# Three pairs of layers merged into one block each, and high parts cast by ScalarE at a stage's opening

**Trace summary.** One profiled execution on the slowest core, in us unless ns is written; L12 is line 12 of the kernel. 1 busy time (PEld: TensorE's weight loads), 2 busy tenths in 40 slices (PEclk: granted clock), 3 DMA queues, 4 the chain that ended last, 5 costly groups with the idle time before them and its releaser, 6 DMA issues. The chain is left out here.

```text
span 3148.8 us, 35652 instructions
## 1 busy us (share of the span) xinstructions
PE 2906.1 (92%) x14270; PEld 2269.2 (72%) x14270; DVE 1055.1 (34%) x1735; ACT 1028.2 (33%) x1461; POOL 1163.1 (37%) x379
## 2 busy tenths in 40 slices
PE   8999999999889988989999899778899989999998
PEld 6887778887689667668878587355687736678876
DVE  2110115997434532341110301556413345431101
ACT  3331232233544314333321321244224444243312
POOL 4444453444363337144444341111232211354442
PEclk9999999999999999999999899888999989999999
DMA  4222132233200223112222123100141111122221
GB/s 154 102 98 94 67 120 80 93 136 132 79 1 26 97 107 125 50 62 99 93 94 104 69 94 149 76 27 14 66 155 68 54 50 41 67 94 93 95 93 65
DMA packets 41571, 266.46 MB, mean 85 GB/s; under 512 B 4208, under 2 KB 5616, under 8 KB 13168
## 3 DMA queue, kind: packets, MB, share of 16 engines
q1 hardware_dynamic: 37856, 256.47, 22.4%
q10 hardware_dynamic: 3600, 8.39, 0.7%
HBM read 248.07 MB, written 16.78 MB: 84 GB/s over the span
## 5 line engine op out<-in xcount | busy, mean ns | idle before, releaser
L207 POOL TENSOR_TENSOR weights_lo<-weights_raw,weights_hi 128x2048 fp32r<-128x2048 f32 x201 | 941.3, 4684 | 1613.1 <-ACT weights_hi L198 1613.1
L228 PE MATMUL psum<-x_hi,weights_hi 128*128 128x512 f32 (+1 forms) x2560 | 1018.3, 398 | 100.1 <-DVE x_lo L331 53.0
L229 PE MATMUL psum<-x_lo,weights_hi 128*128 128x512 f32 (+1 forms) x2560 | 1006.8, 393 | 0.0
L230 PE MATMUL psum<-x_hi,weights_lo 128*128 128x512 f32 (+1 forms) x2560 | 1005.5, 393 | 0.0
L228 PEld LDWEIGHTS psum<-x_hi,weights_hi 128*128 128x128 f32 x2560 | 491.4, 192 | 231.7 <-issue 101.1
L198 ACT ACTIVATE weights_hi<-weights_raw 128x2048 fp32r<-128x2048 f32 x202 | 386.7, 1914 | 818.5 <-PE psum L230 713.3
L230 PEld LDWEIGHTS psum<-x_hi,weights_lo 128*128 128x128 f32 x2560 | 491.4, 192 | 103.1
L229 PEld LDWEIGHTS psum<-x_lo,weights_hi 128*128 128x128 f32 x2560 | 492.0, 192 | 98.1
L377 DVE SCALAR_TENSOR_TENSOR arena<-arena,psum 128x512 f32<-128x512 f32 x66 | 45.4, 687 | 554.4 <-PE psum L230 554.4
L228 PE MATMUL psum<-h_hi,weights_hi 128*128 (+1 forms) x528 | 206.4, 391 | 7.3 <-PEq L342 7.3
L229 PE MATMUL psum<-h_lo,weights_hi 128*128 (+1 forms) x528 | 206.0, 390 | 0.0
(11 more groups left out here) (262 smaller groups left out, 3053.3 us busy)
## 6 DMA issues: line engine op xcount, KB each, us to landing
weights_raw<-in_stream SPq DMA_DIRECT2D x202, 1024.0 KB, 4.8
keep_gates<-arena ACTq DMA_DIRECT2D x24, 256.0 KB, 2.0
arena<-keep_gates SPq DMA_DIRECT2D x3, 2048.0 KB, 8.9
arena<-keep_x SPq DMA_DIRECT2D x3, 2048.0 KB, 7.9
keep_x<-arena SPq DMA_DIRECT2D x2, 2048.0 KB, 12.1
arena<-in_w_k SPq DMA_DIRECT2D x2, 2048.0 KB, 8.4
arena<-in_na_bias SPq DMA_DIRECT2D x1, 3584.0 KB, 12.4
arena<-in_x_t SPq DMA_DIRECT2D x2, 1024.0 KB, 7.9
```

Source lines behind the costliest of these rows:

```text
L207: K.nc.gpsimd.tensor_tensor(K.wlo[:, 1 - slot, :, :], K.raw[:, 1 - slot, :, :], K.whi[:, 1 - slot, :, :].bitcast(F32), ALU.subtract).then_ ...
L228: K.nc.tensor.matmul(out, whi, xhi, start=start, stop=False)
L229: K.nc.tensor.matmul(out, whi, xlo, start=False, stop=False)
L230: return K.nc.tensor.matmul(out, wlo, xhi, start=False, stop=stop)
```

**Timings so far.**

| what | value |
| --- | --- |
| time, median of 3 runs | 3155.65 us |
| profiled execution: time, span | 3150.58 us, 3148.8 us |
| PE busy | 2906.1 us (92%) |
| DVE busy | 1055.1 us (34%) |
| ACT busy | 1028.2 us (33%) |
| POOL busy | 1163.1 us (37%) |
| mean granted TensorE clock | 0.962 |
| weights_lo on POOL (L207) | 201 times, mean 4684 ns |
| weights_hi on ACT (L198) | 202 times, mean 1914 ns |
| weight tile loads (L185) | 1024 KB each, median 4.8 us to landing |
| PE waiting for DVE's x_lo (L331) | 53.0 us in 16 waits, longest 13.7 us |

**Task.**

```python
# block 1, parallel_mixers
y_a = o.reshape(b, l, GDN_VW) @ w_gdn_out
y_c = c @ w_conv_out + b_conv_out
y = sigmoid(g_a) * y_a + sigmoid(g_c) * y_c
m = y @ w_mix_out
x = layer_norm(DN_ALPHA * x + m, ln2_g, ln2_b)
...
# end of block 2, start of block 3
x = x + concatenate([y_ret, y_nsa], axis=-1) @ w_out_2
h = x @ w_in_3
...
# block 3, hybrid_mixer
y_a = neighbourhood_attention_2d(...) @ w_branch_na
y_b = latent_attention(...) @ w_branch_mla
merged = sigmoid(g_a + b_a) * y_a + sigmoid(g_b + b_b) * y_b
m = merged @ w_out_3
x = layer_norm_3(DN_ALPHA_3 * x + m, ln1_g, ln1_b)
```

**Modification.** The stages gdn_out and mix_out, out_2 and in_3, and branches_3 and out_3 become one block each. In the second of each pair, every chunk of the input is split as soon as it has been made (split_ready), into other places of the arena where needed, and TensorE waits for each chunk on y_split. All loads of the merged stage gdn_mix are issued at its start: keep_gates, keep_yc, keep_x and the memory, 7 MB, where gdn_out had 4 MB and mix_out 3 MB. In a stage that opens with a split, VectorE casts the first two chunks (OWN_CASTS) and ScalarE the other six, behind its first weight tile; VectorE makes all subtractions. The first stage of the kernel keeps its casts on VectorE.

```diff
         self.A = place("arena", [P, 56, T], F32, at)
         self.hhi = place("h_hi", [P, FC, T], F32R, at + 8 * T * 4)
         self.hlo = place("h_lo", [P, FC, T], F32R, at + (8 + FC) * T * 4)
+        self.rounded = {u: place(f"rounded_{u}", [P, KC, T], F32R, at + u * T * 4) for u in (12, 24, 32, 36, 44)}
         at += 56 * T * 4
         self.mats = place("mats", [P, len(MATRICES), P], F32, at)
         at += len(MATRICES) * P * 4
...
     tile_loop(pool, name, body)
-def stream_act(K, act, name, evac=None, unroll=False):
+def stream_act(K, act, name, evac=None, unroll=False, first=None):
     def body(t, g, uses, slot, times):
         split_hi(K, act, g + 1, uses + slot, 1 - slot, times)
+        if first and isinstance(t, int) and t == 0:
+            first()
         if evac:
             evac(t, g, slot, times)
     tile_loop(act, name, body, unroll)
...
     return K.nc.tensor.matmul(out, wlo, xhi, start=False, stop=stop)
-def stream_pe(K, pe, name, n=T, t0=0, split=False):
-    xhi, xlo = K.xhi, K.xlo
+def stream_pe(K, pe, name, n=T, t0=0, split=False, x=None, ready="x_split"):
+    xhi, xlo = x or (K.xhi, K.xlo)
     free = [K.s("bank_free_0"), K.s("bank_free_1")]
     done = [K.s("first_done"), K.s("tile_done")]
...
         for j in range(2):
             pe.wait_ge(free[j].sem, free[j].at(t0 - 1))
         for k in range(KC):
-            pe.wait_ge(K.s("x_split").sem, K.s("x_split").at(k + 1))
+            pe.wait_ge(K.s(ready).sem, K.s(ready).at(k + 1))
             for j in range(2):
                 last = three_products(K, K.ps[:, 2 * slot + j, :n], K.whi[:, slot, 8 * j + k, :],
                                       K.wlo[:, slot, 8 * j + k, :], xhi[:, k, :n], xlo[:, k, :n],
...
         split_chunks(self.K, dve, 0)
-def split_chunks(K, dve, unit, n=KC, width=T):
-    s = K.s("x_hi_done")
+def split_ready(K, dve, c, unit, x, ready, n):
+    hi, lo = x
+    done, split = K.s("y_hi_done"), K.s("y_split")
+    dve.wait_ge(ready.sem, ready.at(n))
+    K.nc.vector.tensor_copy(hi[:, c, :], K.A[:, unit, :]).then_inc(done.sem, done.n())
+    dve.wait_ge(done.sem, done.at(c + 1))
+    K.nc.vector.tensor_tensor(lo[:, c, :], K.A[:, unit, :], hi[:, c, :].bitcast(F32), ALU.subtract).then_inc(
+        split.sem, split.n())
+def split_chunks(K, dve, unit, n=KC, width=T, x=None, own=KC):
+    s, other = K.s("x_hi_done"), K.s("x_hi_act")
+    xhi, xlo = x or (K.xhi, K.xlo)
     units = unit if isinstance(unit, list) else [unit + c for c in range(n)]
     for c in range(n + 1):
-        if c < n:
-            K.nc.vector.tensor_copy(K.xhi[:, c, :width], K.A[:, units[c], :width]).then_inc(s.sem, s.n())
+        if c < min(n, own):
+            K.nc.vector.tensor_copy(xhi[:, c, :width], K.A[:, units[c], :width]).then_inc(s.sem, s.n())
         if c == 0:
             continue
         c -= 1
-        dve.wait_ge(s.sem, s.at(c + 1))
-        K.nc.vector.tensor_tensor(K.xlo[:, c, :width], K.A[:, units[c], :width],
-                                  K.xhi[:, c, :width].bitcast(F32), ALU.subtract).then_inc(
+        if c < own:
+            dve.wait_ge(s.sem, s.at(c + 1))
+        else:
+            dve.wait_ge(other.sem, other.at(c - own + 1))
+        K.nc.vector.tensor_tensor(xlo[:, c, :width], K.A[:, units[c], :width],
+                                  xhi[:, c, :width].bitcast(F32), ALU.subtract).then_inc(
             K.s("x_split").sem, K.s("x_split").n())
+def cast_chunks(K, act, unit, own, width=T, x=None):
+    s = K.s("x_hi_act")
+    xhi, xlo = x or (K.xhi, K.xlo)
+    units = unit if isinstance(unit, list) else [unit + c for c in range(KC)]
+    for c in range(own, KC):
+        K.nc.scalar.activation(xhi[:, c, :width], K.A[:, units[c], :width], ACT.Copy).then_inc(s.sem, s.n())
 def phase_ffn_in(K, name, weight=0.5, norm=None):
...
         split_lows(self.K, pool, self.src)
-def phase_stream(K, label, names, pe=None, act=None, dve=None, load=None, load_next=None, pe_last=None, presplit=None, width=T,
+OWN_CASTS = 2
+def phase_stream(K, label, names, pe=None, act=None, dve=None, load=None, load_next=None, pe_last=None, presplit=None, presplit_to=None, width=T,
                  norm=None, stats=None, beside=None):
...
         def _(act_):
             if norm:
                 norm.act(act_)
-            stream_act(K, act_, names, act and (lambda t, g, slot, times: act(act_, t, g, slot)), True)
+            stream_act(K, act_, names, act and (lambda t, g, slot, times: act(act_, t, g, slot)), True,
+                       presplit is not None and (lambda: cast_chunks(K, act_, presplit, OWN_CASTS, width, presplit_to)))
             if beside:
                 beside.act_last(act_)
             if stats:
...
             if beside:
                 beside.dve_start(dve_)
             if presplit is not None:
-                split_chunks(K, dve_, presplit, width=width)
+                split_chunks(K, dve_, presplit, width=width, x=presplit_to, own=OWN_CASTS)
             if norm:
                 norm.dve(dve_)
             if beside:
...
     K.end_block()
-def phase_gdn_out(K):
+def phase_gdn_mix(K):
     nc, s = K.nc, K.s
+    y = K.rounded[36], K.rounded[24]
     def load(sp):
         sp.dma_start(K.A[:, 8:16, :], K.dram["keep_gates"][8:16].rearrange("c p n -> p c n")).then_inc(
             s("reloaded").sem, s("reloaded").n(16))
         sp.dma_start(K.A[:, 16:24, :], K.dram["keep_yc"]).then_inc(s("reloaded").sem, s("reloaded").n(16))
+        sp.dma_start(K.A[:, 0:8, :], K.dram["keep_x"]).then_inc(s("x_back").sem, s("x_back").n(16))
+        sp.dma_start(K.A[:, 48:56, 0:N_MEM], K.dram["mem_t"]).then_inc(s("mem_in").sem, 16)
+    def load_next(sp):
+        sp.wait_ge(s("mem_in").sem, 16)
+    def pe(pe):
+        stream_pe(K, pe, "gdn_out", split=True)
+        stream_pe(K, pe, "mix_out", t0=4, split=True, x=y, ready="y_split")
     def dve(dve, t, g, slot):
         if t == 0:
             dve.wait_ge(s("reloaded").sem, s("reloaded").at(32))
+            dve.wait_ge(s("x_split").sem, s("x_split").at(KC))
+        if t == 4:
+            dve.wait_ge(s("x_back").sem, s("x_back").at(16))
         for j in range(2):
+            wait_bank(K, dve, g, j)
+            if t >= 4:
+                c = 2 * (t - 4) + j
+                nc.vector.scalar_tensor_tensor(K.A[:, c, :], K.A[:, c, :], ALPHA, K.ps[:, 2 * slot + j, :], ALU.mult,
+                                               ALU.add).then_inc(*free_bank(K, j))
+                continue
             c = 2 * t + j
-            wait_bank(K, dve, g, j)
             nc.vector.tensor_tensor(K.A[:, 8 + c, :], K.A[:, 8 + c, :], K.ps[:, 2 * slot + j, :],
                                     ALU.mult).then_inc(*free_bank(K, j))
             dve.wait_ge(s(f"bank_free_{j}").sem, s(f"bank_free_{j}").at(t + 1))
             nc.vector.tensor_tensor(K.A[:, 8 + c, :], K.A[:, 8 + c, :], K.A[:, 16 + c, :], ALU.add).then_inc(
                 s("y_ready").sem, s("y_ready").n())
-    phase_stream(K, "gdn_out", "gdn_out", dve=dve, load=load, presplit=24)
+            split_ready(K, dve, c, 8 + c, y, s("y_ready"), c + 1)
+    phase_stream(K, "gdn_mix", ["gdn_out", "mix_out"], pe=pe, dve=dve, load=load, load_next=load_next, presplit=24, stats=LayerNorm(
+        K, 0, lambda eng, c: eng.wait_ge(s(f"bank_free_{c % 2}").sem, s(f"bank_free_{c % 2}").at(c // 2 + 5)),
+        K.A[:, 32:36, :]))
 def phase_residual(K, label, presplit, reload=True, alpha=ALPHA, stats=True, load_more=None):
...
     K.end_block()
-def phase_branches_3(K):
+def phase_branches_out(K):
     nc, s = K.nc, K.s
     A = K.A
+    y = K.rounded[44], K.rounded[12]
     def pe(pe):
         for t in range(4):
...
                                           K.wlo[:, slot, 4 * m + k, :], K.xhi[:, c, :], K.xlo[:, c, :], k == 0, k == 3)
                 if m in (1, 3):
                     last.then_inc(K.s(("first_done", "tile_done")[m // 2]).sem, 1)
+        pe.wait_ge(s("branch_taken").sem, s("branch_taken").at(12))
+        stream_pe(K, pe, "out_3", split=True, x=y, ready="y_split")
     def dve(dve, t, g, slot):
+        if t == 0:
+            dve.wait_ge(s("x_split").sem, s("x_split").at(KC))
+        if t >= 4:
+            for j in range(2):
+                c = 2 * (t - 4) + j
+                wait_bank(K, dve, g, j)
+                nc.vector.scalar_tensor_tensor(A[:, c, :], A[:, c, :], ALPHA, K.ps[:, 2 * slot + j, :], ALU.mult,
+                                               ALU.add).then_inc(*free_bank(K, j))
+            return
         for m in range(4):
             wait_bank(K, dve, g, m // 2)
             c = 24 + 4 * t + m
...
                 s("branch_taken").sem, s("branch_taken").n())
             if t >= 2:
                 dve.wait_ge(s("branch_taken").sem, s("branch_taken").at(4 * t + m + 1))
-                nc.vector.tensor_tensor(A[:, c - 8, :], A[:, c - 8, :], A[:, c, :], ALU.add)
+                nc.vector.tensor_tensor(A[:, c - 8, :], A[:, c - 8, :], A[:, c, :], ALU.add).then_inc(
```

(42 more changed lines are left out.)

**Predicted.** TensorE was taken to bound these stages, idling only where a stage opens. Terms -9 - 9 - 4.5 - 1.6 + 2 + 9 gave -13.1 us, so 3142 us, range 3132 to 3151.

**Effect.** Run time stayed within half a per cent, down by 0.31%.

The changed kernel takes 3145.38 us, the median of seven runs (3140.68 to 3148.76), against 3155.61 us for the kernel before, also seven runs (3152.74 to 3157.81): 10.2 us less, a ratio of 0.9969 with a 95% interval of 0.9959 to 0.9979. It is faster, as forecast; 13.1 us had been forecast.

The account below looks back on a forecast made before the run.

Parts of the forecast that it names:

- the narrow stage xk: At xk, with chunks 256 wide, the subtraction after the cast still waits for GpSimd: perhaps 2 us lost.
- the opening of xo: At xo's start, ScalarE casts bring little because subtractions still wait for GpSimd: about 0.4 us less.
- the merged pairs: At in_3, mix_out and out_3, merging removes TensorE's idle opening: -9, -9 and -4.5 us.
- the late weight tile: In gdn_out, 7 MB of reloads delay the third weight tile 10.4 us: TensorE stalls 7.5 us, clock loses 1.5, +9 us.
- The casts on ScalarE: At four openings, they bring little since subtractions still wait for GpSimd's 4.6 us: about 0.4 us saved each, -1.6 us.
- The way in which the prediction could have turned out slower: Late tile upsets following tiles, GpSimd-held splits drop the clock: 20 us more, about 3162 us; slower by over 0.2%: 0.04.

**Why the prediction was nearly right, and where it missed.**

The prediction said 3142 us, 13.1 us less; measured were 3145.4 us, 10.2 us less. The main cause of the gain is what it named: the second stage of each merged pair no longer opens with an idle TensorE. With the pairs merged and all casts back on VectorE the kernel took 0.9955 of the time of the kernel before; with the ScalarE casts and no pair merged it took 1.0009. That the sum came this near is in part luck. Stage by stage, the narrow stage xk and the opening of xo came out 6.0 us worse than forecast, and the merged pairs and the late weight tile 2.9 us better.

**The merged pairs (forecast -9, -9 and -4.5 us).** Measured stage by stage: -9.0 us from out_2 to in_3, -9.9 us from gdn_out to mix_out, -5.2 us from branches_3 to out_3. TensorE reads a tile in chunk order and needs the last chunk only after seven, and VectorE is done 1.9 us after the last bank in the simplest pair, out_2 and in_3. In out_3, where VectorE does four operations on every chunk and meets GpSimd, TensorE still waits 2.3 us in three waits, as was expected of it. No run separates what the end of the block cost from what the opening split cost.

**The casts on ScalarE (forecast about -0.4 us at each of four openings).** Right in kind: they save 0.5 us at out_2, 0.3 us at branches_3 and 0.4 us at gdn_out (48.4 us against 48.8, seen where the late weight tile was taken out of the way). Two instructions follow each other in a split, a cast and a subtraction, and both are held up by GpSimd's weights_lo, so whichever meets it loses most of the 4.6 us. The six subtractions took 7.66 us in the changed kernel, and 3.70 us when GpSimd was made to wait until the chunks were split. With that one wait added the kernel fell from a ratio of 0.9969 to 0.9940, and the openings and first tiles of xo and branches_3 from 18.6 and 18.9 to 12.7 and 13.1 us. The Trainium skill's page "SBUF — State Buffer", section "Who interferes with whom", says that a VectorE instruction with two SBUF inputs contends with a GpSimd instruction that reads SBUF, and that the issue order decides which of the two is blocked. The trace agrees on the first, with 7.66 against 3.70 us; on the second it does not everywhere, as the narrow stage shows.

**The narrow stage xk, whose chunks are 256 wide (forecast +2 us): this term was mis-sized, at +5.2 us over xk and xv.** With all casts on VectorE, its sixteen short instructions follow each other without a pause, and GpSimd gave way: its weights_lo took 6.79 us and the splits ran on, those issued after it too. With the casts on ScalarE, VectorE pauses 1.12 us for the first of them, GpSimd starts in that pause, and TensorE waits 3.48 us in the first tile, which takes 6.6 us longer; the later tiles of xk and xv make up 1.4 us of that. With the casts back on VectorE, xk and xv took 48.1 us, as before the change, against 53.2. Behind them, up to xo's start, the changed kernel is 3.0 us faster than the kernel before and 1.4 us faster than with the casts back on VectorE, which leaves a loss of 2.2 or 3.7 us. In both comparisons 1.7 us come from a few matmuls of the attention that run at half clock there (granted clock 0.56 and 0.54) and at full clock in the changed kernel (1.00), so that what xk costs in the end is not shown more closely than this.

**The late weight tile (forecast +9 us: 7.5 us of stall and 1.5 us of clock).** It was +7.7 us: with keep_x and the memory, 3 MB, issued behind two weight tiles, gdn_out took 48.4 us instead of 56.1, and the tile landed after 17.7 us instead of 26.1. The mechanism is as forecast: 7 MB of reloads ahead of the third weight tile, and a wait of TensorE for weights_lo. The stall was smaller, 6.0 us, since the tile came 8.8 us later than in the kernel before (26.1 against 17.3) and not 10.4; the forecast charged each added MB with 3.5 us, and the three cost 2.9 us each. Its own working, 10.4 less 3.2 us of slack, gives 7.2 and not 7.5.

**What was not foreseen**: the opening and first tile of xo, 2.4 us longer in the profiled execution, where about 0.4 us less was forecast. That stretch took 16.2 us in the kernel before and 19.0 us with the pairs merged and all casts back on VectorE, which is the same code there, so this is not shown to be of the change. What differs is where the half clock fell. Before, the twelve matmuls ahead of TensorE's stop ran at half clock (0.43 us from one to the next), and the stop was 0.7 us; in the changed kernel they ran at full clock (0.23 us), the stop was 2.7 us, and about a dozen matmuls behind it ran at half clock. The way in which the prediction could have turned out slower, that the late tile upsets those that follow it, did not occur: the tiles behind it run at 10.88 us each.

**What to carry to other kernels.**

Where a layer follows another on the same engine, splitting its input chunk by chunk as it is made hid the whole opening in two of three pairs and left waits of 2.3 us in the third, since a tile read in chunk order needs the last chunk only at its end; but merging two stages also merges their loads, and what was loaded for the second must not stand in the queue ahead of the first one's weights. Moving an instruction off a contended engine helps only if the next one in the chain is not held by the same thing: here the better cure was to make GpSimd wait for the split, 4.4 us at the full-width openings (ratio 0.9940 against 0.9969), and TensorE did not have to wait for it there. Look for such a hold in the length of single instructions (one of 4.77 us among neighbours of 0.42), not in the busy shares.

**What the runs showed of the hardware.**

- Subtractions of VectorE with both inputs in SBUF are held up by GpSimd's subtraction, not only the casts: six took 7.66 us beside it and 3.70 us without it.
- Which of the two gives way was not the same everywhere. At xk GpSimd took 6.79 us for a 4.6 us instruction while VectorE ran instructions of 0.28 to 0.42 us one after another, so it was held through several of them; at the full-width openings the VectorE instruction lost. Why a chain of short instructions kept its turn was not tried.
- Taking away a stop of TensorE early in a tile gained more than the stop. At branches_3's opening the stop fell from 2.8 to 0.1 us and the opening with its first tile from 18.9 to 13.1 us; the other 3 us are some fifteen matmuls that had started 0.43 us apart, at half clock (1.2 GHz), and now started 0.23 us apart, at full clock (2.4 GHz). The mean granted clock over that opening was 0.73 with the stop and 1.00 without it. The stop alone does not explain the half clock: six of those matmuls ran ahead of it, and at out_2, without a stop after two chunks, the mean was still 0.89.
- The stretch of 247 us that ends with gdn_out's start, which the change does not touch, took 247.0 and 247.5 us in the two kernels without merged pairs and 250.3 to 252.4 us in the four with them. Six traces do not show whether that is chance or belongs to the change; if it belongs to it, the merged pairs cost 4 us there. Another untouched stretch, the part of block 2 that ends with out_2's start, took 314.4 or 314.5 us in four of the kernels and 317.6 and 320.7 in the others. So two spans are a poor measure of a change of 10 us, and single stages are a better one.
